# Reordering weight splits, output steps and transposes at the two ends of a feed-forward block

### Which function is being tuned?

```python
y = jnp.concatenate([a, r], axis=-1) @ w_out[l]           # 1024x1024 weights
x = layer_norm(ALPHA * x + gt1 * y, ln1_g[l], ln1_b[l])
h = x * (1.0 + sc2) + sh2
f = jnp.square(jax.nn.relu(h @ w_ff1[l])) @ w_ff2[l]      # 1024x4096, 4096x1024
x = layer_norm(ALPHA * x + gt2 * f, ln2_g[l], ln2_b[l])
...
u = _rmsnorm(h, norm_g)                                   # second block, h is x
p = u @ w_in
```

### Which lines change?

Six edits, all of order or of a wait, none of arithmetic:

- The output projection's last four steps go back to alternate quarters 2 and 3 of a tile.
- The cut of feed-forward chunk 0 moves behind row tile 6 on both engines: from after tile 5 to the start of tile 7 on ScalarE, and behind the evacuation of quarter 2 of tile 7 on VectorE.
- In each group the cut of chunk 4g+2 moves from before to after the work on F1 block m = 5.
- The last group's F2 steps take both halves of each tile in turn from tile 0 on.
- The transposes of `U` for rows 0 to 511 move from behind the last F2 step to before the last two, and ScalarE's copies of them from tile 5 to tile 6.
- GpSimd no longer waits for chunk 2's cut before tile 6 of its first scaling.

```diff
             steps = [(n, t) for n in range(2) for t in range(8)] + [(2, 0), (2, 1), (3, 0), (3, 1)] + [
                 (n, t) for t in range(2, 8) for n in (2, 3)]
-            if third_first:
-                steps[-4:] = [(2, 6), (2, 7), (3, 6), (3, 7)]
...
         def act_cut(i):
             A.wait_ge(*fw_in[i % 2][i // 2 + 1])
-            A.wait_ge(*(chunk_used(i - 2) if i >= 2 else wo_mm[(30, 32)[i]]))
+            A.wait_ge(*(chunk_used(i - 2) if i >= 2 else wo_mm[31 + i]))
...
         def f2_steps(g):
-            last = [(n, t) for n in range(2) for t in range(2)] + [(n, t) for t in range(2, 8) for n in range(2)]
-            return last if g == 7 else [(n, t) for n in range(2) for t in range(8)]
+            return [(n, t) for t in range(8) for n in range(2)] if g == 7 else [(n, t) for n in range(2) for t in range(8)]
...
                                                 wh[:, k, :], wl[:, k, :]) for k in range(4)]).then_inc(f2_mm.up(), 1)
-            pe_u_turn(0)
+                    if g == 7 and (n, t) == (1, 6):
+                        pe_u_turn(0)
...
                     A.wait_ge(*f1_mm[q + 1])
-                    if m == 5:
-                        act_cut(4 * g + 2)
...
                     act.copy(HHH[:, 2 * cc + fb, 512 * th:512 * th + 512], QB[q % 2]).then_inc(f1_hi.up(), 1)
+                    if m == 5:
+                        act_cut(4 * g + 2)
...
-                if t == 5:
+                if t == 6:
                     for c in range(8):
                         A.wait_ge(*u_tr[c + 1])
...
-                    if m == 5:
-                        dve_cut(4 * g + 2)
                     V.wait_ge(*f1_relu[q + 1])
...
+                    if m == 5:
+                        dve_cut(4 * g + 2)
                 dve_cut(4 * g + 3)
...
-                if t == 6:
-                    G.wait_ge(*fc_lo[3])
...
         def wo_act_after(t):
+            if t == 7:
+                act_cut(0)
             act_ln_std(t, ln1_var, ln1_std)
             if t in EARLY:
                 act_ff_turn(0, EARLY[t])
-            if t == 5:
-                act_cut(0)
...
             if t in EARLY:
                 dve_ff_turn(0, EARLY[t])
-            if t == 5:
+
+        def wo_evac_cut(t, n, ps):
+            wo_evac(t, n, ps)
+            if (n, t) == (2, 7):
                 dve_cut(0)
...
-                        wo_evac, wo_ev, wo_dve_after, wo_act_after, wo_pe_after,
-                        third_first=True)
+                        wo_evac_cut, wo_ev, wo_dve_after, wo_act_after, wo_pe_after)
```

More of the change, by code:

```diff
@@ L1216, in project @@
         def project(tag, x_mm, wd, src, scale_of, areas, first_load, pe_ready, act_ready, dve_ready, dve_evac, evac_done,
-                    dve_after, act_after, pe_after, order=range(8), third_first=False):
+                    dve_after, act_after, pe_after, order=range(8)):
             xh, xl, wr, wh, wl = areas
```

### What does the profiler show before the change?

How to read it: one execution, slowest core, us unless ns; L and a number is a source line. 1 busy time by engine, 2 the same in 40 slices (tenths; PEclk the granted TensorE clock), 3 DMA queues, 4 the chain that set the end, 5 groups by cost and what they waited for, 6 DMA issues and landing times. The chain is left out here.

```text
span 3112.7 us, 36756 instructions
## 1 busy us (share of the span) xinstructions
PE 2920.2 (94%) x15010; PEld 2262.6 (73%) x15010; DVE 1855.2 (60%) x2789; ACT 1195.2 (38%) x1850; POOL 405.5 (13%) x243
## 2 busy tenths in 40 slices
PE   8999898999999999999998998799898879999998
PEld 3444576887888888874556975794778868887777
DVE  5775656567444444572556437622224489999998
ACT  3110644232121211142333335422332357777776
POOL 1112300003000000021000000000000027433333
PEclk9999999999999999999999999999999989999999
DMA  9320100021111111122000010203002489999996
GB/s 326 102 81 21 45 1 1 28 68 55 54 41 55 43 52 41 54 73 91 1 1 28 28 41 1 82 29 134 1 1 64 183 302 368 389 387 384 380 379 255
DMA packets 129682, 363.39 MB, mean 117 GB/s; under 512 B 14475, under 2 KB 66985, under 8 KB 104929
## 3 DMA queue, kind: packets, MB, share of 16 engines
q1 hardware_dynamic: 112976, 330.19, 29.1%
q0 software_dynamic: 16528, 30.76, 2.7%
HBM read 356.69 MB, written 29.38 MB: 124 GB/s over the span
## 5 line engine op out<-in xcount | busy, mean ns | idle before, releaser
L180 PE MATMUL PS<-BIG 128*128 128x512 f32 (+10 forms) x2448 | 666.9, 441 | 44.3 <-ACT BIG L2279 17.1
L180 PEld LDWEIGHTS PS<-BIG 128*128 128x128 f32 (+4 forms) x2448 | 348.7, 189 | 295.9 <-issue 238.6
L2943 DVE TENSOR_TENSOR ML<-MR,MH 128x2048 fp32r<-128x2048 f32 x144 | 330.2, 2304 | 29.3 <-ACT MH L2938 28.9
L180 PE MATMUL PS<-MH,MX 128*128 128x512 f32 x1024 | 323.5, 398 | 11.6 <-DVE ML L2943 9.6
L2938 ACT CAST MH<-MR 128x2048 fp32r<-128x2048 f32 x144 | 275.4, 1914 | 93.8 <-DMA MR<-in_w_e_up 42.8
L180 PEld LDWEIGHTS PS<-MH,MX 128*128 128x128 f32 x1024 | 190.8, 190 | 56.3 <-DVE ML L2943 16.4
L180 PE MATMUL PS<-FWH,FHH 128*128 128x512 f32 x512 | 200.2, 391 | 5.1 <-DVE XR L1606 2.1
L180 PE MATMUL PS<-ML,MX 128*128 128x512 f32 x512 | 201.2, 393 | 0.0
L180 PE MATMUL PS<-FXH,FWH 128*128 128x512 f32 x512 | 200.1, 391 | 0.8 <-DVE FWL L1458 0.8
L180 PE MATMUL PS<-FXH,FWL 128*128 128x512 f32 x512 | 199.9, 390 | 0.0
L180 PE MATMUL PS<-FXL,FWH 128*128 128x512 f32 x512 | 199.8, 390 | 0.0
(11 more groups left out here) (477 smaller groups left out, 6065.9 us busy)
## 6 DMA issues: line engine op xcount, KB each, us to landing
MR<-in_w_e_gate SPq DMA_DIRECT2D x50, 1024.0 KB, 19.2
MR<-in_w_e_up SPq DMA_DIRECT2D x48, 1024.0 KB, 21.0
MR<-in_w_e_down SPq DMA_DIRECT2D x46, 1024.0 KB, 19.5
FWR<-in_w_ff SPq DMA_DIRECT2D x32, 1024.0 KB
XR<-in_w_e_down SPq DMA_DIRECT2D x18, 1024.0 KB, 18.7
BC<-in_w_ada SPq DMA_DIRECT2D x32, 512.0 KB, 3.7
XR<-in_w_e_up SPq DMA_DIRECT2D x16, 1024.0 KB, 21.1
XR<-in_w_e_gate SPq DMA_DIRECT2D x14, 1024.0 KB, 19.3
```

The costliest lines, as they stand in the source:

```text
L180: ins = pe.matmul(o, l, r, start=(start and n == 0), stop=(n == len(pairs) - 1), skip_group_check=True)
L2943: dve.tensor_tensor(cut_at(ML, i), raw(i), cut_at(MH, i).bitcast(F32), ALU.subtract).then_inc(e.w_lo.up(), 1)
```

### How long did it take before?

| quantity | value |
|---|---|
| time, median of 3 (lowest to highest) | 3114.5 us (3112.69 to 3119.4) |
| profiled execution: time, span | 3114.5 us, 3112.7 us |
| TensorE matmul busy | 2920.2 us, 94% |
| VectorE / ScalarE / GpSimd busy | 1855.2 (60%) / 1195.2 (38%) / 405.5 us (13%) |
| mean granted TensorE clock, share of full speed | 0.979 |

### What was expected?

The prediction took TensorE to set the pace through both ends of the first feed-forward, so its standstills count. Front 6 us plus tail 12.7 us gave about 18.7 us, to 3133 us; range 3125 to 3141.

### Did it help?

Change in run time: +0.87%.

The changed kernel takes 3142.6 us (median of 4 runs, 3137.1 to 3146.8), before 3115.1 us beside it: a ratio of 1.0087 (95% interval 1.0074 to 1.0100), 27 us slower. That is the forecast direction, but 9 us more than the forecast and just above its range. The profiled execution took 3141.1 us, with a span of 3139.2 us and a mean granted clock of 0.974, where before has a span of 3112.7 us and 0.979. Single runs scatter: over all the runs on record the median is 3141.5 us for the changed kernel (24 runs, 3137.1 to 3148.6) and 3118.1 us for the kernel before (23 runs, 3112.0 to 3122.6), which is 23 us apart. A few of the 27 us may therefore be scatter.

What follows compares the result with a forecast made beforehand.

Steps and rivals of the forecast that it cites:

- forecast direction: Whole kernel: slower, chance 0.94; same 0.04, faster 0.02.
- the groups in between: Groups other than the first: the moved cut of chunk 4g+2 has slack there, so no loss.
- Start of the feed-forward: First weight chunk cut after evacuations and row tile 6's norm: 4.4 us later, about 1.0 us returning at chunk 1.
- Chunk 2: Cut behind the first group's sixth output block: ends about 3 us later, some 1.5 us returning at the first evacuations.
- Tail: Last group to next projection: copies end near 1404, projection starts near 1408, not 1395.17: +12.7 us.
- The new order of the last group's steps: Last group: TensorE waits about one step (2.7 us) earlier, but VectorE limits there; no cost counted.
- the front: First feed-forward's beginning, cuts of chunks 0 and 2 together: about +6 us.
- a lowered clock after the long idle could add some: TensorE after its long idle, said behind the sum: a slower clock might add time; no size given.
- GpSimd's effect: Cut of chunk 2: later by more than about 3 us if GpSimd, no longer held back, slows VectorE; extra unsized.

### Why the kernel became slower, and why the forecast was too small

**Main cause.** The kernel became 27 us slower, 0.87%, because TensorE, which works almost without a pause in this part, now stands still at five places where it hardly stood before: 13.2 us for cut weights where 2.4 us were before, 5.3 us for the rows to be transposed, and 6.8 us for the copies of the transposes. (Other waits of 6.3 us in all went.) The largest part is the new place of transposes and copies: with these two put back alone, the stretch from the last group's second product to the next projection fell from 67.4 to 55.7 us (before: 53.2), and the whole kernel from 3142.6 to 3136.0 us. With the copies alone put back it fell to 58.8 us, so most of that part, 8.6 of 11.7 us, is due to the copies: they stand in ScalarE's list behind tile 6's scaling, and TensorE can't go on to the last two steps before its transposes have room. With the cut of chunk 0 and the cut of chunk 4g+2 put back as well, the whole kernel took 1.0011 of the time before (1.0000 to 1.0022), so these three parts of the change carry nearly all of the loss.

**The forecast, step by step.**

- It had the direction, the place of the long waits, and the groups in between right: the stretch from the eighth evacuation of the first group to the last group's second product is 587.32 us with and without the change, though the cut of chunk 4g+2 moved in every group.
- Start of the feed-forward, with the cut of chunk 0 behind tile 6's norm: forecast 4.4 us later, less 1.0 us that returns at chunk 1. Measured 4.28 us and 1.0 us. What was missing: behind the wait of 5.06 us the granted clock is 0.57 in an 8 us window that had 1.00 before, and the first two output blocks of the first product take about 2.0 us longer. So this term is 5.3 us and not 3.4 us. With the cut of chunk 0 put back it went to zero.
- Chunk 2, the first of the chunks 4g+2, now cut behind the sixth output block: forecast 3 us, less 1.5 us that returns, with a word that GpSimd could add to it. Measured 5.5 us. The second product starts 4.6 us later and not 3, as the cut takes 4.08 us in place of 2.29 because GpSimd no longer waits and works beside it; TensorE waits 4.65 us for it; and the next twelve matmuls run at half clock, 5.3 us instead of 2.9 us. About 1.5 us returned, as forecast. With the cut put back alone 3.8 us of the 5.5 us went; with it back and GpSimd's wait still missing 1.65 us stayed.
- Tail, where the transposes now stand ahead of the last two steps and their copies behind tile 6's scaling: forecast 12.7 us, measured 14.2 us. The end of the copies was forecast near 1404 us; it came at 1413.2 us, and less the 9.0 us by which the last group already started later that is 1404.2 us. The missing 1.5 us lie in TensorE's own work at half clock: its last transposes end about 0.6 us later against the copies than forecast, and the two steps behind them take about 0.8 us longer. The new order of the last group's steps was put at nothing here, and the copies did end as forecast without it; with transposes and copies put back, 2.5 us over before stayed in this stretch.
- The step that failed is the size of the front, the term for chunk 0 and chunk 2 together: it was put at 6 us (its own terms, 4.4 less 1.0 and 3 less 1.5, add up to 4.9) and is 10.7 us. Of the missing 5.8 us over these terms, about 2.0 and 2.4 us are the lowered clock behind the two waits, and about 1.6 us the later end of chunk 2's cut, which GpSimd slows, less 0.2 us in the other terms. Both causes were named, but without a size: "a lowered clock after the long idle could add some" stands behind the sum, and GpSimd's effect was left open. The stretches that the change touches make 24.9 us where 18.7 us were forecast; the rest of the 27 us lies in unchanged code and in the scatter of the runs.

**The clock as a cause, shown.** With matmuls of no use put into the waits, so that TensorE was busy in them, the three stretches (start of the feed-forward, chunk 2, last group with its transposes) became 2.2, 1.0 and 1.7 us shorter (4.9 us together), and their mean granted clock rose from 0.88, 0.90 and 0.87 to 1.00, 0.98 and 1.00. The whole time, 3140.0 us in place of 3142.6, does not show this beyond the scatter, so the stretches of one profile each carry it. About 5 of the 24.9 us are the clock. That is a lower bound, since one of the waits was only filled in part. With the clock nearly as before, the three stretches are still 20.1 us longer than before, which leaves that much to the waits.

**What the change does not explain.** In the profiled executions 3.3 us of the difference lie behind the start of the next projection and -1.7 us ahead of tile 5's norm in the output projection, both in code that is the same. That the clock differs from run to run in the same code was seen at one place: behind a wait of 3.48 us at the same place, the granted clock in an 8 us window was 1.00 in the changed kernel and 0.60 with the cut of chunk 4g+2 put back. Whether the 3.3 us are of that kind is not settled. All seven kernels with a part of the change took 3.3 to 7.2 us longer there than the one profile of the kernel before, and TensorE's busy time explains it in some (1586.3 us in the changed kernel, 1582.9 us before) and not in others (1582.8 us with transposes and copies put back).

The Trainium skill, on the page "TensorE: Matmul & The Clock Gate", section "What's actually happening", says that the throttled state is the default and that activity releases it. The trace agrees: 0.50 to 0.57 behind the long waits, 1.00 from 1397 to 1410 us once matmuls filled them, where the unfilled kernel has 0.50 from 1399 to 1412 us.

The Trainium skill, on the page "SBUF — State Buffer", section "Who interferes with whom", says that a VectorE instruction with two SBUF inputs contends with a GpSimd instruction that reads SBUF. The trace agrees: the same subtraction of two SBUF tiles took 2.29 us alone and 4.08 to 4.16 us beside GpSimd's instructions on rows in SBUF.

### What carries over to other kernels?

Where one engine is busy nearly all the time, read each move in the lists of the helping engines as a question: does the busy engine's next input come later, and behind what? Work that releases its buffers (here ScalarE's copies of the transposes) should not stand behind a chain that itself waits for the latest data. When a wait of several us on TensorE is forecast, price the stretch behind it at half clock as well; here that was about 5 of the 25 us that the change cost in its stretches.

### What did the runs show of the hardware?

A wait of 5 us on TensorE was followed by matmuls at half clock for about 5 us: their starts lay 0.43 us apart, from 678.97 us to 682.81 us, and 0.23 us apart from 683.41 us on. At 3.5 us it depended on the run: in the 8 us behind a wait of 3.47 or 3.48 us at the same place, the clock was 1.00 in three profiles, 0.79 in three and 0.66 in one. A wait of 2.82 us, in the kernel with both cuts and the transposes and copies put back, was followed by 0.81 in the next 8 us. Transposes in an otherwise idle stretch, 1399 to 1412 us, ran at 0.50 throughout, and 16 of them took 3.7 us in place of the 2.0 that they took where matmuls filled the waits.
